# A gate-table store moved from ScalarE's queue to SyncE's, and the order in which its tiles are written

## The chip, the cores and the metric

The kernel runs on one core of a Trainium2 chip. Five engines work from their own instruction streams: PE (TensorE, matmuls), DVE (VectorE), ACT (ScalarE), POOL (GpSimd) and SP (SyncE, which here only starts transfers). They wait for each other through semaphores. Sixteen DMA engines move data between HBM and the on-chip memory (SBUF); PE writes its results to eight PSUM banks. The metric is the time of one execution in microseconds. One execution of the kernel before was recorded by the profiler, and all rows below are from it.

## What is computed

One layer of a streaming encoder on 512 tokens of width 1024 in float32: a mixing sub-layer (windowed attention beside a gated MLP), then a channel mixer of 16384 single-neuron experts. The change lies in the channel mixer:

```python
q = (xt @ w_query).reshape(T, PEER_HEADS, 2, D_HALF)
s = jnp.einsum('thpd,hpnd->thpn', q, sub_keys)
top_s, top_i = lax.top_k(s, PEER_TOPK)
cand = top_s[:, :, 0, :, None] + top_s[:, :, 1, None, :]
best_s, best_c = lax.top_k(cand.reshape(T, PEER_HEADS, 256), PEER_TOPK)
ids = (i1 * N_KEYS + i2)          # i1, i2: the two key numbers of each pick
gates = jax.nn.softmax(best_s, axis=-1)
a = jnp.einsum('tkd,td->tk', expert_down[idb], xb)
act = jax.nn.gelu(a) * gb
y = jnp.einsum('tk,tkd->td', act, expert_up[idb])
```

Each token picks 128 experts out of 16384 = 128 x 128 (first key number times 128 plus second).

## The kernel before

For 384 of the 512 tokens no expert is gathered. The kernel multiplies all 128 tiles of 128 experts with the tokens (`multiply_down`, lines 1604 to 1612, three float32r products for one float32 product), takes Gelu, multiplies by a gate that is zero where an expert was not picked, and multiplies with `peer_up` (`multiply_up`, line 1660). The last 128 tokens go another way: POOL gathers their rows by indirect DMA, and DVE does their dots.

The gates come from a table, `gates_dram[first key, second key, token]` in HBM. It is built in the **gate stage**, 24 turns of 16 tokens each (`TURNS`), from 494 us to 684 us of the profile. One turn on each engine:

- PE: `gate_products` twice (line 1635, u = 0 and 1, each in halves s = 0 and 1): for each token the product of two one-hot rows, a 128x128 matrix of gates, four tokens to a PSUM bank. Then `multiply_down` of one expert tile. The half s = 1 waits for ACT's and POOL's one-hot rows (`act_hot`, `pool_hot`).
- ACT: for u = 0 and 1 `gates_out` (line 852, two PSUM banks copied into `stage`), then `hot_rows` (line 843, a part of the one-hot rows of the next turn). Then `early` (line 780): Gelu of this turn's expert tile, and `down_hi` (line 768), which waits for the tile `down` that is multiplied two turns later and splits off its high part.
- DVE and POOL: the rest of the one-hot rows, and on DVE `down_lo` (line 1163), the low part of the split.
- SP: `next_down` (line 429) starts the 512 KB load of the tile two ahead once its buffer is free, `store_gel` (line 425) stores 192 KB of Gelu results for later.

A stretch of 4 turns (64 tokens, `CHUNK_T`) is a **chunk**; there are 6. The tile `stage` holds one chunk, 128 first keys x 64 tokens for each of 128 second keys on the partitions, and there are two of them. At the end of a chunk `store_chunk` (line 867) writes 4 MB to HBM in pieces of 256 bytes. It is issued by ACT, whose DMAs have a hardware queue of their own (q10 in the profile), while SP's go to q1. The last chunk is stored in four DMAs: 16 + 16 keys, which the first gate loads of the next stage wait for (`stored_part[0]`), then 30 and 66 keys (`stored_part[1]`).

After the gate stage comes the **round stage**, 41 rounds that run from 699 us to the end: two `multiply_down` and three `multiply_up` each, with gates and stored Gelu results loaded by SP. Its first `multiply_up` needs one loaded gate tile (`load_gate`, line 436) multiplied on DVE (`gele`, line 1309), split on ACT (`parts_hi`) and DVE (`parts_lo`).

Of the kernel before, what the change touches and what calls it, by code (L numbers as in the profile page):

```python
# [46 lines left out]
KEYS = 128  # L47
# [19 lines left out]
TB = 8  # L67
# [14 lines left out]
PER_HEAD, BETWEEN, TURNS = 2, 6, TD // (2 * TB)  # L82
IN_HEADS = PER_HEAD * PH
FIRST_G = IN_HEADS + BETWEEN
EARLY = FIRST_G + TURNS
ROUNDS = (TILES - EARLY) // 2
CHUNK_T = 64
CHUNKS = TD // CHUNK_T
TURNS_C = CHUNK_T // (2 * TB)
# [47 lines left out]
def build_block(nc, x, c, w_ada, b_ada, g_pre_mix, g_post_mix, g_pre_ffn, g_post_ffn, w_in, attn_sinks,  # L137
                sgu_norm, sgu_w, sgu_b, w_out, peer_query, peer_keys, peer_down, peer_up, down_t, keys_t, out):
    ctx = ExitStack()
    with ctx:  # L140
        def sem(name):
            return ctx.enter_context(nc.semaphore(name))
# [121 lines left out]
        stage = [r(f"stage{i}", [KEYS, CHUNK_T]) for i in range(2)]  # L264
# [23 lines left out]
        bank = [ctx.enter_context(nc.psum_tensor(f"bank{i}", [P, 512], F32)) for i in range(8)]  # L288
        gates_dram = nc.dram_tensor("gates_dram", [TILES, KEYS, TD], F32).ap()
# [15 lines left out]
        def one(view, n):  # L305
            return view[bass.ds(n, 1)].rearrange("o p m -> (o p) m")

        def one_down(n):
# [10 lines left out]
        stored = [sem(f"stored{i}") for i in range(2)]  # L319
# [7 lines left out]
        stored_part = [sem(f"stored_part{i}") for i in range(2)]  # L327
# [13 lines left out]
        act_h2, act_wq, act_q, act_sc, act_gexp, act_pick, act_g = (  # L341
            sem(n) for n in ("act_h2", "act_wq", "act_q", "act_sc", "act_gexp", "act_pick", "act_g"))
# [29 lines left out]
        def _(sp):  # L372
# [49 lines left out]
            def load_down(n, s):  # L422
                sp.dma_start(down[s][:], one_down(n)).then_inc(down_in[s], 16)

            def store_gel(n, s):
                sp.wait_ge(act_gelu, n + 1)
                sp.dma_start(one(gel_dram, n), gel[s][:]).then_inc(gel_out[s], 16)

            def next_down(n, s):
                sp.wait_ge(dve_dlo, n + 1)  # L430
                load_down(n + 2, s)
# [30 lines left out]
            for j, n in enumerate((0, EARLY, EARLY + 1)):  # L462
                load_up(n, j)

            with sp.Fori(0, TURNS // 2) as i:
                for s in range(2):
                    next_down(FIRST_G + 2 * i + s, s)
                    store_gel(FIRST_G + 2 * i + s, s)
            for s in range(2):
                sp.wait_ge(gel_out[s], 16 * (EARLY // 2))  # L470
            load_gel(0, 0)
# [173 lines left out]
        def _(act):  # L645
# [134 lines left out]
            def early(n, s, first=False):  # L780
                early_gelu(n, s, first=first)
                down_hi(n + 2, s)
# [69 lines left out]
            def gates_out(w, i, u):  # L852
                for s in range(2):
                    act.wait_ge(pe_g, 4 * (TURNS_C * w + i) + 2 * u + s + 1)
                    act.activation(
                        stage[w % 2][:, :, bass.ds(i * (2 * TB) + u * TB + 4 * s, 4)],
                        bank[1 + 2 * u + s][:].rearrange("p (t i) -> p i t", t=4),
                        ACT.Copy).then_inc(act_g, 1)

            def gates_turn(w, i, e, last=False):  # L860
                for u in range(2):
                    gates_out(w, i, u)
                    if not last:
                        hot_rows(2 * (TURNS_C * w + i) + u + 2, u)
                early(FIRST_G + TURNS_C * w + i, e)

            def store_chunk(w, keys_1, signal):
                act.dma_start(gates_dram[keys_1, :, w * CHUNK_T:(w + 1) * CHUNK_T].rearrange("i p t -> p i t"),
                              stage[w % 2][:, keys_1, :]).then_inc(signal, 16)

            for u in range(2):
                hot_rows(u, u)
# [2 lines left out]
            for w in range(CHUNKS):  # L875
                if w >= 2:
                    act.wait_ge(stored[w % 2], 16 * (w // 2))
                if w < CHUNKS - 1:
                    with act.Fori(0, TURNS_C // 2) as i:
                        for e in range(2):  # L880
                            gates_turn(w, 2 * i + e, e)
                else:
                    for i in range(TURNS_C):
                        gates_turn(w, i, i % 2, last=i == TURNS_C - 1)
                act.wait_ge(act_g, (w + 1) * (CHUNK_T // 4))
                if w < CHUNKS - 1:
                    store_chunk(w, slice(0, KEYS), stored[w % 2])
                else:
                    store_chunk(w, slice(0, 16), stored_part[0])
                    store_chunk(w, slice(EARLY, EARLY + 16), stored_part[0])  # L890
                    store_chunk(w, slice(16, EARLY), stored_part[1])
                    store_chunk(w, slice(EARLY + 16, KEYS), stored_part[1])


            def parts_hi(j, c, first=False):
# [821 lines left out]
```

## Time and profile before

| | |
|---|---|
| median of 3 runs | 1598.14 us (1596.62 to 1599.39) |
| the profiled execution's own time | 1596.62 us |
| its span | 1594.8 us |
| PE busy | 1488.6 us (93%) |
| DVE busy | 1194.6 us (75%) |
| ACT busy | 628.5 us (39%) |
| POOL busy | 680.8 us (43%) |
| one turn of the gate stage | 7.76 us |
| DMA moved | 390.55 MB |

The span is the time between the first and the last record; 1.8 us of the profiled execution lie around it. A turn's length is the distance between the starts of PE's gate products (563.31 and 571.07 us). In the names of the profile, `bank` is PSUM, `dhi` and `dlo` are the split tile of `peer_down`, `gel` the Gelu results, `gele` those loaded back from HBM. "SPq" and "ACTq" mark the issue of a DMA by that engine, which is not the transfer itself. The granted clock (PEclk) is 1.00 at 2.4 GHz and 0.50 at 1.2 GHz.

### The profile page before, as it was taken

How to read it: one execution, taken by the hardware profiler on the slowest of the kernel's cores; microseconds unless marked ns; L12 is line 12 of the kernel's file. 1: busy time of each engine (PE TensorE's matmuls, PEld its weight loads, DVE VectorE, ACT ScalarE, POOL GpSimd, SP SyncE). 2: the span in 40 equal slices, each digit the busy share in tenths (PEclk: the TensorE clock that was granted, in tenths of full speed). 3: DMA queues.
4: the chain of work that ended last, by engine and by line, in shares of the span. 5: the costliest groups of instructions: out<-in, count | busy, mean ns of one | idle time of the engine just before them, and what ended most of it. 6: DMA issues, size and time to landing. Idle time of an engine off the chain costs nothing.

```text
span 1594.8 us, 26301 instructions
## 1 busy us (share of the span) xinstructions
PE 1488.6 (93%) x7670; PEld 1277.6 (80%) x7670; DVE 1194.6 (75%) x2435; ACT 628.5 (39%) x1026; POOL 680.8 (43%) x715
## 2 busy tenths in 40 slices
PE   3999997998769999969999999999999999999994
PEld 3575545987659999958888888888888888888883
DVE  6546437799986788748787777778777787777777
ACT  1114324544346777623333333333333333333322
POOL 0000011566445666626444444455445444445461
PEclk9999998999979999989999999999999999999998
DMA  9962301332124799899999999998999999998984
GB/s 331 361 224 106 106 26 39 102 118 99 55 75 161 203 237 238 229 331 364 309 317 317 314 321 312 311 315 313 318 315 318 311 320 312 314 314 307 312 270 151
DMA packets 248575, 390.55 MB, mean 245 GB/s; under 512 B 119576, under 2 KB 165728, under 8 KB 248416
## 3 DMA queue, kind: packets, MB, share of 16 engines
q1 hardware_dynamic: 112704, 230.50, 42.4%
q0 software_dynamic: 36864, 134.23, 24.1%
q10 hardware_dynamic: 98976, 25.43, 7.0%
q8 instruction: 16, 0.26, 0.1%
q14 instruction: 15, 0.12, 0.0%
HBM read 353.80 MB, written 36.31 MB: 245 GB/s over the span
## 4 chain that ended last, share of the span: by engine, by line
PE 68%; DVE 9%; issue 4%; DMA 1%; ACT 1%; POOL 1%; DVEq 0%; ACTq 0%; POOLq 0%; SPq 0%
PE bank L1668 11%; PE bank L1667 10%; PE bank L1666 10%; PE bank L1609 10%; PE bank L1611 10%; PE bank L1610 10%; PE bank L1644 5%; DVE topi L1156 2%; DVE dlo L1165 1%; DVE top L1153 1%; DVE score L1160 1%; DMA gates_dram<-stage 1%; DVE pick L1176 1%; DVE bests L1153 1%; DMA rows_d<-in_peer_down,idx_d 0%
## 5 line engine op out<-in xcount | busy, mean ns | idle before, releaser
L1609 PE MATMUL bank<-h2hi,dhi 128*128 128x384 f32 x1024 | 348.1, 340 | 32.3 <-DVE dlo L1165 32.3
L1611 PE MATMUL bank<-h2hi,dlo 128*128 128x384 f32 x1024 | 345.1, 337 | 0.0
L1610 PE MATMUL bank<-h2lo,dhi 128*128 128x384 f32 x1024 | 344.6, 337 | 0.0
L1666 PE MATMUL bank<-uhi,ahi 128*128 128x512 f32 x768 | 302.9, 394 | 25.3 <-DVE ulo L1323 25.3
L1668 PE MATMUL bank<-uhi,alo 128*128 128x512 f32 x768 | 304.1, 396 | 0.0
L1667 PE MATMUL bank<-ulo,ahi 128*128 128x512 f32 x768 | 303.4, 395 | 0.0
L1609 PEld LDWEIGHTS bank<-h2hi,dhi 128*128 128x128 f32 x1024 | 194.3, 190 | 38.4 <-DVE dlo L1165 25.0
L610 POOL DMA_INDIRECT rows_u<-in_peer_up,idx_u x128 | 168.7, 1318 | 104.2 <-POOL idx_u L608 97.4
L1165 DVE TENSOR_TENSOR dlo<-down,dhi 128x1024 fp32r<-128x1024 f32 x128 | 179.0, 1399 | 45.4 <-ACT dhi L772 42.0
L1610 PEld LDWEIGHTS bank<-h2lo,dhi 128*128 128x128 f32 x1024 | 194.3, 190 | 4.2
L1611 PEld LDWEIGHTS bank<-h2hi,dlo 128*128 128x128 f32 x1024 | 194.0, 189 | 0.0
L1666 PEld LDWEIGHTS bank<-uhi,ahi 128*128 128x128 f32 x768 | 145.2, 189 | 56.5 <-issue 26.4
L610 POOL DMA_INDIRECT rows_d<-in_peer_down,idx_d x128 | 141.6, 1106 | 99.2 <-POOL idx_d L608 99.2
L1283 DVE SCALAR_TENSOR_TENSOR junk<-rows_d,h2nat 128x1024 f32<-128x1024 f32 x128 | 159.5, 1246 | 27.0 <-DVE y L1295 23.5
L1668 PEld LDWEIGHTS bank<-uhi,alo 128*128 128x128 f32 x768 | 145.1, 189 | 32.8
L1295 DVE SCALAR_TENSOR_TENSOR y<-rows_u,coef,y 128x1024 f32<-128x1024 f32 x128 | 164.0, 1281 | 7.7 <-DMA rows_u<-in_peer_up,idx_u 2.1
L1667 PEld LDWEIGHTS bank<-ulo,ahi 128*128 128x128 f32 x768 | 145.0, 189 | 30.4
L1323 DVE TENSOR_TENSOR ulo<-up,uhi 128x1024 fp32r<-128x1024 f32 x128 | 156.0, 1218 | 1.6 <-ACT uhi L901 1.6
L548 POOL TENSOR_TENSOR wqlo<-wq,wqhi 128x1024 fp32r<-128x1024 f32 x16 | 38.3, 2398 | 266.4 <-ACT wqhi L744 266.4
L608 POOL COPY idx_u<-ids 128x1 uint32 (+1 forms) x128 | 49.1, 384 | 223.8 <-DVE y L1295 223.4
L772 ACT ACTIVATE dhi<-down 128x1024 fp32r<-128x1024 f32 x128 | 134.6, 1053 | 20.5 <-DMA down<-in_down_t 20.4
L1309 DVE TENSOR_TENSOR gel<-gel,gate 128x384 f32<-128x384 f32 x84 | 47.2, 563 | 116.0 <-ACT gel L909 116.0
(203 smaller groups left out, 2196.6 us busy)
## 6 DMA issues: line engine op xcount, KB each, us to landing
down<-in_down_t SPq DMA_DIRECT2D x128, 512.0 KB
up<-in_peer_up SPq DMA_DIRECT2D x128, 512.0 KB, 5.0
ada<-in_w_ada SPq DMA_DIRECT2D x12, 2048.0 KB, 16.3
gate<-gates_dram SPq DMA_DIRECT2D x128, 192.0 KB
gates_dram<-stage ACTq DMA_DIRECT2D x5, 4096.0 KB, 25.3
gel_dram<-gel SPq DMA_DIRECT2D x46, 192.0 KB, 2.1
gele<-gel_dram SPq DMA_DIRECT2D x44, 192.0 KB
wq<-in_peer_query SPq DMA_DIRECT2D x16, 512.0 KB, 4.0
```

The lines of the kernel that those rows point to most:

```text
L610: return gp.indirect_dma_start(rows_[k][:], None, table[0], bass.IndirectOffsetOnAxis(ap=idx[k][:, 0:1], axis=0))
L772: act.activation(dhi[s][:], down[s][:], ACT.Copy).then_inc(act_dhi, 1)
L1165: ve.tensor_tensor(dlo[s][:], down[s][:], dhi[s][:].bitcast(F32), ALU.subtract).then_inc(dve_dlo, 1)
L1283: ve.scalar_tensor_tensor(out=junk[:], in0=rows_d[k][:], scalar=1.0, in1=h2nat[:], op0=ALU.mult, op1=ALU.mult, accum_out=dots[:, k:k + 1]) ...
L1295: ve.scalar_tensor_tensor(out=y[:], in0=rows_u[k][:], scalar=coef[:, k:k + 1], in1=y[:], op0=ALU.mult, op1=ALU.add).then_inc(dve_add, 1)
L1323: ve.tensor_tensor(ulo[j][:], up[j][:], uhi[j][:].bitcast(F32), ALU.subtract).then_inc(dve_ulo[j], 1)
L1609: pe.matmul(bank[7 * s][:, 0:TD], dhi[s][:, k, :], h2hi[:, k, 0:TD], start=k == 0, stop=False)
L1610: pe.matmul(bank[7 * s][:, 0:TD], dhi[s][:, k, :], h2lo[:, k, 0:TD], start=False, stop=False)
L1611: last = pe.matmul(bank[7 * s][:, 0:TD], dlo[s][:, k, :], h2hi[:, k, 0:TD], start=False, stop=k == KT - 1)
L1666: pe.matmul(got[:], ahi[j][:, tokens], uhi[j][:, half], start=first, stop=False)
L1667: pe.matmul(got[:], ahi[j][:, tokens], ulo[j][:, half], start=False, stop=False)
L1668: done = pe.matmul(got[:], alo[j][:, tokens], uhi[j][:, half], start=False, stop=last)
```

## The change

Two things are edited. The calls of `store_chunk` leave ACT's program and stand in SP's: SP's single loop over the 24 turns becomes six loops of 4 turns, and behind each SP waits for the chunk's last `gates_out` (`act_g`) and starts the store. And the copy in `gates_out` names its elements in another order: before, for each first key the four tokens (PSUM read in steps of 512 bytes, SBUF written in runs of four elements, 16 bytes); now, for each token all 128 first keys (PSUM read in a row, SBUF written one element every 256 bytes). The same values go to the same places.

```diff
--- before.py
+++ after.py
@@ -462,10 +462,22 @@
             for j, n in enumerate((0, EARLY, EARLY + 1)):
                 load_up(n, j)
 
-            with sp.Fori(0, TURNS // 2) as i:
-                for s in range(2):
-                    next_down(FIRST_G + 2 * i + s, s)
-                    store_gel(FIRST_G + 2 * i + s, s)
+            def store_chunk(w, keys_1, signal):
+                sp.dma_start(gates_dram[keys_1, :, w * CHUNK_T:(w + 1) * CHUNK_T].rearrange("i p t -> p i t"),
+                             stage[w % 2][:, keys_1, :]).then_inc(signal, 16)
+
+            for w in range(CHUNKS):
+                with sp.Fori(0, TURNS_C // 2) as i:
+                    for s in range(2):
+                        next_down(FIRST_G + TURNS_C * w + 2 * i + s, s)
+                        store_gel(FIRST_G + TURNS_C * w + 2 * i + s, s)
+                sp.wait_ge(act_g, (w + 1) * (CHUNK_T // 4))
+                if w < CHUNKS - 1:
+                    store_chunk(w, slice(0, KEYS), stored[w % 2])
+            store_chunk(CHUNKS - 1, slice(0, 16), stored_part[0])
+            store_chunk(CHUNKS - 1, slice(EARLY, EARLY + 16), stored_part[0])
+            store_chunk(CHUNKS - 1, slice(16, EARLY), stored_part[1])
+            store_chunk(CHUNKS - 1, slice(EARLY + 16, KEYS), stored_part[1])
             for s in range(2):
                 sp.wait_ge(gel_out[s], 16 * (EARLY // 2))
             load_gel(0, 0)
@@ -853,8 +865,8 @@
                 for s in range(2):
                     act.wait_ge(pe_g, 4 * (TURNS_C * w + i) + 2 * u + s + 1)
                     act.activation(
-                        stage[w % 2][:, :, bass.ds(i * (2 * TB) + u * TB + 4 * s, 4)],
-                        bank[1 + 2 * u + s][:].rearrange("p (t i) -> p i t", t=4),
+                        stage[w % 2][:, :, bass.ds(i * (2 * TB) + u * TB + 4 * s, 4)].rearrange("p i t -> p t i"),
+                        bank[1 + 2 * u + s][:].rearrange("p (t i) -> p t i", t=4),
                         ACT.Copy).then_inc(act_g, 1)
 
             def gates_turn(w, i, e, last=False):
@@ -863,10 +875,6 @@
                     if not last:
                         hot_rows(2 * (TURNS_C * w + i) + u + 2, u)
                 early(FIRST_G + TURNS_C * w + i, e)
-
-            def store_chunk(w, keys_1, signal):
-                act.dma_start(gates_dram[keys_1, :, w * CHUNK_T:(w + 1) * CHUNK_T].rearrange("i p t -> p i t"),
-                              stage[w % 2][:, keys_1, :]).then_inc(signal, 16)
 
             for u in range(2):
                 hot_rows(u, u)
@@ -882,14 +890,6 @@
                 else:
                     for i in range(TURNS_C):
                         gates_turn(w, i, i % 2, last=i == TURNS_C - 1)
-                act.wait_ge(act_g, (w + 1) * (CHUNK_T // 4))
-                if w < CHUNKS - 1:
-                    store_chunk(w, slice(0, KEYS), stored[w % 2])
-                else:
-                    store_chunk(w, slice(0, 16), stored_part[0])
-                    store_chunk(w, slice(EARLY, EARLY + 16), stored_part[0])
-                    store_chunk(w, slice(16, EARLY), stored_part[1])
-                    store_chunk(w, slice(EARLY + 16, KEYS), stored_part[1])
 
 
             def parts_hi(j, c, first=False):
```

On SP, the loop of the gate stage before, with what follows it (`down_98` and `down_99` are the two buffers of `down`, `gel_104` and `gel_105` those of `gel`):

```order
L465 UNCONDITIONAL_BRANCH
L465 ISA
L423 ISA [waits dve_dlo]
L423 DMA down_98<-in_down_t 128x1024
L427 ISA [waits act_gelu]
L427 DMA gel_dram<-gel_104 128x384
L423 ISA [waits dve_dlo]
L423 DMA down_99<-in_down_t 128x1024
L427 ISA [waits act_gelu]
L427 DMA gel_dram<-gel_105 128x384
L465 REGISTER_ALU
L465 COMPARE_AND_BRANCH
```

And after the change, the end of a chunk (the first four rows close its loop) and the beginning of the next:

```order
L427 ISA [waits act_gelu]
L427 DMA gel_dram<-gel_105 128x384
L470 REGISTER_ALU
L470 COMPARE_AND_BRANCH
L466 DMA gates_dram<-stage_154 128x128x64 [waits act_g]
L470 UNCONDITIONAL_BRANCH
L470 ISA
L423 ISA [waits dve_dlo]
L423 DMA down_98<-in_down_t 128x1024
L427 ISA [waits act_gelu]
L427 DMA gel_dram<-gel_104 128x384
```

The 4 MB store now stands ahead of the next tile's load in SP's stream. At the end of the last chunk SP's stream reads, after the change:

```order
L427 DMA gel_dram<-gel_105 128x384
L470 REGISTER_ALU
L470 COMPARE_AND_BRANCH
L466 DMA gates_dram<-stage_155 128x16x64 [waits act_g]
L466 DMA gates_dram<-stage_155 128x16x64
L466 DMA gates_dram<-stage_155 128x30x64
L466 DMA gates_dram<-stage_155 128x66x64
L440 DMA gele<-gel_dram 128x384 [waits gel_out1,gel_out0]
L437 DMA gate_156<-gates_dram 128x384 [waits stored_part0,stored1,stored0]
```

All four stores of the last chunk stand ahead of the loads with which the round stage begins; before, the row behind the loop was the load of `gele`.

## Rows read from the trace of the kernel before

**Rows 1.** The page, the chain that ended last, shares by engine.
```profile
PE 68%; DVE 9%; issue 4%; DMA 1%; ACT 1%; POOL 1%; DVEq 0%; ACTq 0%; POOLq 0%; SPq 0%
```

**Rows 2.** The page, DMA issues: count, KB each, median us from issue to landing.
```profile
gates_dram<-stage ACTq DMA_DIRECT2D x5, 4096.0 KB, 25.3
gel_dram<-gel SPq DMA_DIRECT2D x46, 192.0 KB, 2.1
```

**Rows 3.** Timeline of ACT's and SP's DMA issues: start, us, engine, line, work.
```profile
555.97 0.38 ACTq L868 DMA_DIRECT2D gates_dram<-stage  x1
...
556.40 0.35 SPq L427 DMA_DIRECT2D gel_dram<-gel  x1
557.29 0.34 SPq L423 DMA_DIRECT2D down<-in_down_t  x1
```

**Rows 4.** Timeline of ACT, one turn; in brackets the idle time before, and its releaser.
```profile
563.60 0.49 ACT L778 ACTIVATE gel<-bank 128x384 f32<-128x384 f32 x1 [2.16 <-PE bank L1611]
564.28 1.06 ACT L772 ACTIVATE dhi<-down 128x1024 fp32r<-128x1024 f32 x1 [0.19 <-DMA down<-in_down_t]
565.24 1.07 ACT L855 ACTIVATE stage<-bank 128x512 f32 x2
...
569.02 0.51 ACT L850 ACTIVATE onehot<-onehot,ones 128x256 f32<-128x256 f32 x1
571.27 0.49 ACT L778 ACTIVATE gel<-bank 128x384 f32<-128x384 f32 x1 [1.74 <-PE bank L1611]
```

**Rows 5.** Timeline of PE, gate products of the next turn.
```profile
571.07 3.73 PE L1644 MATMUL bank<-gated,onehot 128*128 128x128 f32 x32
```

**Rows 6.** Timeline of SP, DVE and ACT at the start of the kernel.
```profile
2.28 0.41 SPq L383 DMA_DIRECT2D ada<-in_w_ada  x1
2.73 2.37 SPq L387 DMA_DIRECT2D x<-in_x  x4
...
10.39 0.88 DVE L977 TENSOR_SCALAR part<-ada,c_col 128x512 f32<-128x512 f32 x2 [3.45 <-DMA ada<-in_w_ada]
...
11.67 1.06 ACT L652 ACTIVATE xn<-x 128x1024 f32<-128x1024 f32 x1 [7.31 <-DMA x<-in_x]
```

**Rows 7.** Windows: stretch, its length, PEclk, DMA share, GB/s, beside a store.
```profile
525.50:526.00 0.50, 1.00 0.11 24
...
528.50:529.00 0.50, 1.00 0.82 218
...
530.00:530.50 0.50, 1.00 0.77 137
...
534.50:535.00 0.50, 1.00 1.27 289
```

**Rows 8.** Chain of waits in order of time: start, us, what.
```profile
680.40 11.06 DMA gates_dram<-stage
691.54 3.80 DMA gate<-gates_dram
695.46 0.57 DVE gele L1309
...
698.93 0.77 PE bank L1666
...
700.97 0.43 PE bank L1667
...
704.67 0.23 PE bank L1668
```

**Rows 9.** Windows of PE: stretch, length, PE busy, PEclk, DMA share, GB/s.
```profile
689.00:699.00 10.00, 0.07 (x1) 0.50 1.16 310
699.00:702.00 3.00, 3.00 (x7) 0.50 1.10 360
```

**Rows 10.** Groups by line and form on ACT, 512 elements read from PSUM.
```profile
L855 ACT ACTIVATE stage<-bank 128x512 f32 x80 | 43.1, 587 | 0.0
...
L789 ACT ACTIVATE pqT<-bank 128x512 f32<-128x512 f32 x16 | 9.4, 590 | 24.4 <-PE bank L1556 24.4
```

## The prediction

> **What bounds the kernel now.** I read the page first. The chain that ended last is PE for 68% of the span, and DMA has only 1% of it [rows 1]. So a change in ScalarE's copies or in the queue of a store costs or saves nothing by itself; it counts only where it makes PE wait, or ends a wait of PE. I then looked at the gate stage turn by turn in the timelines. PE does not wait there; ACT does, 2.16 us for PE's result and 0.19 us for a tile in the turn shown [rows 4]. What PE can be made to wait for is ACT's one-hot rows, and in front of those in ACT's stream stands the wait for the tile `down`. So the question is when that load lands. The one long wait of PE is at the end of the stage: from the store of the first pieces of the last chunk (11.06 us) over the gate load (3.80 us) to the first `multiply_up` at 698.93 [rows 8].
>
> **The loads behind the store.** Before, the 4 MB store is issued at 555.97 on ACT's queue and the next tile's load at 557.29 on SP's [rows 3]; the load has landed by 564.28, when ACT stops waiting for it [rows 4], 7.0 us later, though the store takes 25.3 us [rows 2]. After the change both are on SP's queue, the store first. Whether a queue works in order is to be seen at the kernel's start: SP issues a 2 MB load at 2.28 and four 512 KB loads from 2.73 on. The 2 MB are there at 10.39, and the first 512 KB at 11.67 [rows 6]. So a load issued 0.45 us behind a large one lands only when that is through, 8.9 us after its own issue, and then within 1.3 us. I take this order for the store too.
>
> How long does the store take when nothing else is between? The windows beside a store [rows 7] show three speeds: 218 GB/s, 137 GB/s, and 289 GB/s. 4.19 MB take 19.2, 30.6 or 14.5 us by them. I take 218, which stands beside no tile load; 137 comes up only just ahead of a waiting load, 289 in stretches after one, and its packets overlap (share 1.27). A check: 25.3 us less three tiles and three Gelu stores (2.2 MB at about 400 GB/s, 5.5 us, estimated from the 1.3 us of 512 KB) leaves 19.8 us.
>
> Then, on the clock of rows 3: Gelu store at 556.40, chunk store at 556.8, its first data 1.1 us later (as before: the store four turns of 7.76 us earlier, issued at 524.9, moves its first data late in the slice from 525.5 [rows 7]), so 557.9; end of data 577.1; the tile 1.3 us later, 578.4; and 1.0 us for landing, since a Gelu store alone takes 2.1 us [rows 2] of which its data explain about half. The tile lands at 579.4 instead of 564.28.
>
> **What hides it, and what not.** ACT's stream behind that wait is: `dhi`, copies, one-hot rows of u = 0, copies, one-hot rows of u = 1, which end at 569.53, 5.25 us after `dhi` starts [rows 4]. PE needs the last of them for the last quarter of its gate products, at 571.07 + 3/4 of 3.5 = 573.7 (the 3.73 us less the tail of the last product) [rows 5]. So the tile may land 4.1 us late, by 568.4, for free (the rows of u = 0 have 4.5 us by the same working). It lands at 579.4: PE waits **11.0 us**. Queued behind ACT's wait are the copies that free PSUM banks and the Gelu, which have more time than the one-hot rows. On SP the later Gelu store and tile load are in the same queue; the tile lands about 2 us after the first, and ACT needs it only some 6 us after it goes on, so the second turn of a chunk waits for nothing more. The third and fourth find an empty queue: four turns bring 19.2 us of store and about 7.5 us of loads and Gelu stores, within 31 us. The stall comes once in each of 5 chunks.
>
> **The clock.** In the long wait PE's granted clock falls to 0.50 and stays there for the first 3 us of new work [rows 9]; matmuls of 512 columns start every 0.43 us there and every 0.23 us later [rows 8]. Some 3.3 us at this level cost 1.5 us. Before the change PE never stops in these 24 turns; after it, it stops 11 us in five of them. 5 x (11.0 + 1.5) = **62.5 us**.
>
> **The end of the stage.** All four stores of the last chunk are now ahead of the first loads of the round stage. On the clock of before: Gelu store at 680.56, its data and then 4.19 MB from about 682.4 on, 19.2 us, to 701.6; the loads of `gele` and the first gate tile 1.0 us, landing 1.0: 703.6, where DVE before starts at 695.46 [rows 8]. The steps from there to PE are unchanged, the clock is low there already before. **+8.1 us**. It is less if the store is faster: 3.4 us at 289 GB/s. POOL's first gathers wait for the store of the chunk before, which lands some 6 us sooner; they are off the chain.
>
> **The copies.** The read side can give nothing: `stage<-bank`, which reads PSUM in steps of 512 bytes, takes 587 ns, and `pqT<-bank`, which reads 512 elements in a row, 590 ns [rows 10]. The write side, one element every 256 bytes, no row of ACT shows. From the rows on either side: nothing, as the strided read costs nothing, or a doubled time per element. From 384 to 512 elements the copy grows from 0.49 to 0.587 us [rows 4, 10], 0.75 ns an element, so doubled is +0.38 us, +1.5 us a turn of four. That is hidden in a plain turn (2.35 us idle) but not in the five stalled ones, since the four copies lie between `dhi` and the one-hot rows: +7.7 us. I take zero, with the nearest row. The Trainium skill ("SBUF — State Buffer", section "Door 1: The DMA port swizzle") says that SBUF has lines of 16 bytes and that each access that crosses to a new line pays a penalty, without which four float32 in a row go free. By it the old order writes one line per run of four and the new one a line per element, so it speaks against this change; by it the sum would be 7.7 us higher at twice the time.
>
> Issuing the last four stores keeps ACT's stream busy before, but its next work comes behind `gele` at 695.46 [rows 8], so nothing is won by taking them away. SP has only loads to issue.
>
> **Sum.** 1596.6 (the profiled execution, 1.5 us under the median of the runs shown) + 62.5 + 8.1 = 1667.2 us; **1667** predicted.
>
> **Rivals.**
> - *The store holds nothing back.* The store and the loads interleave on SP's queue as they do across two queues. It decides as long as the tile lands within 11.1 us of its issue (557.29 to 568.4). For it: the tile takes 7.0 us beside the store today, so there is room. Against it: the loads in order [rows 6]. Then nothing in the stage moves, PE stays the bound, and the time is 1597, perhaps 1 to 3 us less at the stage's end, where the first pieces no longer share with a second queue: not slower. The Trainium skill ("DMA: Bandwidth & Descriptors", section "Issuing engines are not separate DMA queues") says that DMAs of all engines run on the same 16 DMA engines and interleave, and that issuing from several engines saves only the time of issue; by it the move would cost nothing, 1597. Rows 3 and 4 against rows 6 say that the queue matters: 7.0 us from issue to landing beside a store on the other queue, 8.9 behind half its bytes on its own.
> - *The store is quicker alone*, 289 GB/s all along: the tile lands 4.7 us earlier, stalls of 6.3 us with 0 to 1.5 us of low clock, and 3.4 us at the end: 1631 to 1639.
> - *The store is no quicker alone* than its 25.3 us today: the tile lands at 556.8 + 25.3 + 1.3 = 583.4, stalls of 15.0 us, 12 us at the end: 1596.6 + 5 x 16.5 + 12 = 1691. At 137 GB/s throughout, the other end, stalls of 22.4 us and 19.5 at the end: 1736.
> - *The scattered write is slow.* Doubled: 1667 + 7.7 = 1675. Tripled, +3.0 us a turn: 0.7 us more than a plain turn's idle time in 19 turns, 15.4 in the stalled ones: about 1696.
>
> **Chances.** Forecast 0.68 (its own range 1650 to 1685); quicker store 0.10; no quicker 0.10; slow write 0.05; nothing held back 0.07. The range to hold the time 8 times in 10 reaches from the quick store to above the slow one: 1632 to 1697. A measurement of this kernel tells 0.2%, 3 us, from no change. Only the case of nothing held back is not slower: 0.05 within 0.2%, 0.02 faster; slower 0.93.
>
> **What would show it.** Right: in the gate stage ACT's `dhi` waits for DMA about 15 us (now 0.19) in one turn out of four, five times; PE has five waits of about 11 us for ACT in L1644, and PEclk falls in each; turns without one stay at 7.76 us; the 4 MB store on SP's queue takes about 21 us from issue to landing; the first `multiply_up` starts 8 us later against the stage's last `multiply_down`; the copies still take 587 ns. Wrong: tile loads that land within 11 us of their issue while a store is under way, copies near 1 us, or a round stage whose length changes by more than a few us.

## The result, and the profile after

The changed kernel takes 1681.08 us (median of 4 runs, 1679.28 to 1682.18) against 1598.77 us (median of 4): 1.0516 times as long, 95% interval 1.0498 to 1.0534. The profiled execution took 1681.2 us, 84.6 more than that of before; 70.6 were forecast.

The page of the changed kernel, the chain that ended last and two DMA issues (count, KB each, median us from issue to landing), answering to [rows 1, 2]:

```profile
PE 58%; DVE 9%; DMA 7%; issue 5%; ACT 3%; SPq 2%; POOL 1%; ACTq 0%; DVEq 0%; POOLq 0%
...
gates_dram<-stage SPq DMA_DIRECT2D x5, 4096.0 KB, 21.1
gel_dram<-gel SPq DMA_DIRECT2D x46, 192.0 KB, 1.9
```

PE's share of the chain fell from 68% to 58%, DMA's rose from 1% to 7%, and SP's stream, which was nowhere before, has 2%. The store takes 21.1 us from issue to landing instead of 25.3: nothing shares with it now, and that is the trouble. The timeline of SP's issues around the first store (start, us, engine, line, work):

```profile
526.53 0.35 SPq L427 DMA_DIRECT2D gel_dram<-gel  x1
527.09 0.40 SPq L466 DMA_DIRECT2D gates_dram<-stage  x1
527.83 18.43 SPq L423 DMA_DIRECT2D down<-in_down_t  x1
...
557.80 0.34 SPq L427 DMA_DIRECT2D gel_dram<-gel  x1
...
572.12 0.34 SPq L427 DMA_DIRECT2D gel_dram<-gel  x1
```

And that of ACT behind it:

```profile
550.56 1.06 ACT L784 ACTIVATE dhi<-down 128x1024 fp32r<-128x1024 f32 x1 [16.35 <-DMA down<-in_down_t]
551.53 1.93 ACT L867 ACTIVATE stage<-bank 128x512 f32 x2
...
557.16 0.47 ACT L790 ACTIVATE gel<-bank 128x384 f32<-128x384 f32 x1
...
564.33 0.47 ACT L790 ACTIVATE gel<-bank 128x384 f32<-128x384 f32 x1
```

The tile load behind the store is started at 527.83; SP's stream is held in that issue for 18.43 us, and ACT gets the tile at 550.56, after a wait of 16.35 us where [rows 4] has 0.19. From the Gelu store to `dhi` it is 24.0 us (23.0 by the forecast's working). The chunk, from Gelu store to Gelu store four turns on, takes 572.12 - 526.53 = 45.6 us instead of 31.0. The copies `stage<-bank` are the second difference: two take 1.93 us here, and [rows 4] has 1.07.

PE in the same stretch, its timeline:

```profile
552.63 6.16 PE L1644 MATMUL bank<-gated,onehot 128*128 128x128 f32 x32 [11.28 <-ACT stage L867]
```

And windows of it (stretch, length, PE busy, PEclk, DMA share, GB/s):

```profile
541.00:543.50 2.50, 0.36 (x3) 1.00 0.92 217
543.50:552.60 9.10, 0.00 (x0) 0.50 0.83 232
552.60:557.00 4.40, 4.37 (x19) 0.50 0.00 0
```

PE waits 11.28 us for ACT, by name for the copy that frees a PSUM bank (`stage`, L867): PE goes on at 552.63, 1.1 us after the first of ACT's copies starts (551.53). Then PE runs at the lower clock for another 4.4 us, busy for 4.37 of them: its 32 gate products take 6.16 us instead of 3.73 [rows 5]. In the first window the store alone moves 217 GB/s, the 218 that the forecast took [rows 7]. Five such waits make 58.2 us, by PE's waits (engine, line, waited for: us in total, times, longest):

```profile
PE bank L1644 <- ACT stage L867: 58.2, 5, 12.1
PE bank L1666 <- DVE ulo L1323: 37.1, 3, 25.4
```

The second row holds the wait at the end of the stage, 25.4 us where PE waited 14.9. The chain of waits there, answering to [rows 8]:

```profile
753.68 0.39 SPq L466
754.12 4.47 SPq L466
...
765.01 9.87 SPq L440
774.99 3.38 DMA gate<-gates_dram
...
781.96 0.77 PE bank L1666
```

Four stores are issued, each held back by the one ahead; then the issue of the small `gele` load holds SP's stream for 9.87 us, and only at 774.99 is the gate load started, which takes 3.38 us.

**Where the 84.6 us are**, by the Gelu stores that mark the stage on SP. The first chunk ends at 525.36 before and 526.53 after: 1.2 us, ahead of any store. From there to the last Gelu store (680.56 before, 753.12 after) it is 155.2 and 226.6: **71.4 us** for five stores, 14.3 each. From there to the first `multiply_up` 18.4 and 28.8: **10.5 us**. What is left, 1.5 us, lies in the round stage. The 1.2 and 1.5 are of the size by which runs of one kernel differ (2.8 us between those of before; the first chunk ends anywhere between 525.1 and 526.7 in the traces of this document), and were not pursued.

### The profile page after: what moved, and what is told of

The parts are those of the page before. It is cut to its first block, busy times and chain, and to the rows that moved or that the text cites. A ratio compares the mean times of both kernels' runs of the same rounds, so it can differ in the third digit from the quotient of the medians.

```text
span 1679.4 us, 26306 instructions
## 1 busy us (share of the span) xinstructions
PE 1506.0 (90%) x7670; PEld 1291.8 (77%) x7670; DVE 1194.8 (71%) x2435; ACT 663.1 (39%) x1026; POOL 679.2 (40%) x715
## 4 chain that ended last, share of the span: by engine, by line
PE 58%; DVE 9%; DMA 7%; issue 5%; ACT 3%; SPq 2%; POOL 1%; ACTq 0%; DVEq 0%; POOLq 0%
PE bank L1668 10%; PE bank L1667 10%; PE bank L1666 10%; PE bank L1609 8%; PE bank L1611 8%; PE bank L1610 8%; DMA down<-in_down_t 7%; PE bank L1644 2%; ACT stage L867 2%; DVE topi L1156 1%; DVE dlo L1165 1%; DVE top L1153 1%; SPq L466 1%; DVE score L1160 1%; SPq L440 1%
## 5 line engine op out<-in xcount | busy, mean ns | idle before, releaser
L1644 PE MATMUL bank<-gated,onehot 128*128 128x128 f32 x768 | 101.8, 294 | 58.4 <-ACT stage L867 58.2
L1644 PEld LDWEIGHTS bank<-gated,onehot 128*128 128x128 f32 x768 | 98.7, 208 | 61.7 <-ACT stage L867 59.8
## 6 DMA issues: line engine op xcount, KB each, us to landing
gates_dram<-stage SPq DMA_DIRECT2D x5, 4096.0 KB, 21.1
```

What stands on the lines that cost most here:

```text
L1644: last = pe.matmul(bank[1 + 2 * u + s][:, k * P:(k + 1) * P], onehot2[u][:, 4 * s + k, :], gated1[u][:, 4 * s + k, :], start=True, stop=True)
```

## The experiments

The kernel before was timed anew beside each group of runs, and a ratio is to its median there: 1597.33 us beside e1, e2, e3 and e5, 1598.00 beside e4, e7 and e8, 1597.20 beside e9 and e10.

### One half of the change each

`e1_store_only` has the store on SP and the copies as before; in `e2_copy_only` the store stays on ACT and the copies are written in the new order.

```diff
--- e1_store_only (against the changed kernel)
-                        stage[w % 2][:, :, bass.ds(i * (2 * TB) + u * TB + 4 * s, 4)].rearrange("p i t -> p t i"),
-                        bank[1 + 2 * u + s][:].rearrange("p (t i) -> p t i", t=4),
+                        stage[w % 2][:, :, bass.ds(i * (2 * TB) + u * TB + 4 * s, 4)],
+                        bank[1 + 2 * u + s][:].rearrange("p (t i) -> p i t", t=4),
--- e2_copy_only (against the kernel before: the same four lines the other way round)
```

> The store moved to SP's queue, the copies in the order of before. Theory: each 4 MB store holds the tile load behind it (24.0 us from the Gelu store to the tile in the changed kernel, 19.9 of them more than PE can do without), and the copies' longer time is exposed only where ACT is late behind that load. Then a chunk grows by 12.0 us of wait and 1.5 us of low clock, 13.5 instead of 14.55, the end by 10 us: 1597 + 67.5 + 10 = 1675 us, copies 587 ns. Rival 1: the slow copies are hidden everywhere, so the move alone makes the whole loss: 1681. Rival 2: the slow copies are exposed with their full four times 0.5 us in each stalled turn and the lower wait of the forecast holds: 1667.

Measured: 1676.02 us against 1597.33, ratio 1.0487 (1.0469 to 1.0504). SP's timeline:

```profile
526.53 0.35 SPq L427 DMA_DIRECT2D gel_dram<-gel  x1
...
570.86 0.34 SPq L427 DMA_DIRECT2D gel_dram<-gel  x1
```

And ACT's:

```profile
550.31 1.06 ACT L784 ACTIVATE dhi<-down 128x1024 fp32r<-128x1024 f32 x1 [16.09 <-DMA down<-in_down_t]
...
555.45 0.47 ACT L790 ACTIVATE gel<-bank 128x384 f32<-128x384 f32 x1
```

And PE's waits:

```profile
PE bank L1644 <- ACT stage L867: 53.5, 5, 10.9
```

The tile arrives as in the changed kernel (550.31), but the four copies behind ACT's wait are done 1.7 us sooner, ACT's Gelu runs at 555.45 instead of 557.16, and the chunk takes 570.86 - 526.53 = 44.3 us instead of 45.6. By the same division as above, the five stores cost 66.7 us (13.3 each) and the end 9.6 us (from the last Gelu store at 748.43 to the first `multiply_up` at 776.40: 28.0 us against 18.4). So the move alone makes 78.7 us by the medians, and 1676.02 is 1 us above the theory's 1675. The theory's 13.5 us a chunk is right as a sum, not in its parts: PE waits 10.7 us where it had 12.0 (its "19.9" still holds the 7.9 us that a tile takes in the kernel before), and the products behind the wait take 2.6 us more (6.31 us in this trace) where it had 1.5. Rival 2's 1667 falls. Rival 1's 1681 is 5 us off, and the two ratios' intervals still touch; the traces tell them apart, with a chunk of 44.3 against 45.6 us.

> The copies in the new order (one element every 256 bytes), the store on ACT's queue as before. Theory: a copy takes 1.1 us instead of 0.59, a turn's four copies 2.0 us more, and ACT has 2.35 us idle in a turn of 7.76, so it stays hidden: 1597 to 1600, within 0.2% of before. Rival: ACT's one-hot rows come too late for PE now that the tile load is used as soon as it lands (0.2 to 0.7 us of waits beside each store), and every turn beside a store grows by 0.3 us or more: 24 turns, 1604 or above.

Measured: 1597.75 us against 1597.33, ratio 1.0001 (0.9992 to 1.0011). The group of the copies, by line and form (count, busy us, mean ns):

```profile
L855 ACT ACTIVATE stage<-bank 128x512 f32 x80 | 79.5, 1098 | 0.0
```

And one turn in ACT's timeline:

```profile
564.13 0.49 ACT L778 ACTIVATE gel<-bank 128x384 f32<-128x384 f32 x1 [0.68 <-PE bank L1611]
...
571.80 0.49 ACT L778 ACTIVATE gel<-bank 128x384 f32<-128x384 f32 x1 [0.31 <-PE bank L1611]
```

A copy takes 1.098 us instead of 0.587, and no cost can be measured: ACT's idle time before the Gelu shrinks from 2.16 and 1.74 us [rows 4] to 0.68 and 0.31. The medians alone do not settle whether the two edits add up (alone 0.4 and 78.7 us, together 82.3, with intervals that touch); the traces say that they do not, as PE's five waits grow from 53.5 to 58.2 us. The slow copies cost where the store has made ACT late: there ACT works through a turn in 7.17 us (557.16 to 564.33 in the changed kernel), where it needs 7.76 - 2.35 = 5.4 with the old ones [rows 4], and catches up with PE more slowly. By the stage's Gelu stores that is 71.4 - 66.7 = 4.7 us in all.

### Is it the order in the queue?

`e3_load_first` starts the same DMAs from the same stream with the next tile's load ahead of the store; `e5_loads_on_act` keeps the store on SP and moves the tile loads to ACT's queue; `e4_quarters` cuts the store in four and lets one tile load through between them. All three have the old copies.

```diff
--- e3_load_first (against e1_store_only, SP)
+            next_down(FIRST_G, 0)
             for w in range(CHUNKS):
-                with sp.Fori(0, TURNS_C // 2) as i:
-                    for s in range(2):
-                        next_down(FIRST_G + TURNS_C * w + 2 * i + s, s)
-                        store_gel(FIRST_G + TURNS_C * w + 2 * i + s, s)
+                if w < CHUNKS - 1:
+                    with sp.Fori(0, TURNS_C // 2) as i:
+                        for s in range(2):
+                            store_gel(FIRST_G + TURNS_C * w + 2 * i + s, s)
+                            next_down(FIRST_G + TURNS_C * w + 2 * i + s + 1, 1 - s)
     ... (the last chunk: the same order, without a load behind its last turn)
                 sp.wait_ge(act_g, (w + 1) * (CHUNK_T // 4))
     ...
```

> As e1_store_only, but SP starts the next tile's load ahead of the chunk's store instead of behind it; only the order of two DMAs in one stream changes. Theory (a queue works in order): that tile lands in time, and the one after it, issued a turn later, lands about 24 us after the store's issue where ACT needs it 7.8 us later than the first: the wait falls from 12 to about 4.5 us a chunk, with less low clock: 1597 + 5 x 5 + 10 = 1632. Rival (the store slows all loads that run beside it, whatever their place): no change against e1_store_only, 1667 to 1681.

Measured: 1638.47 us, ratio 1.0257 (1.024 to 1.0275). Exchanging two neighbouring DMAs brings back 37.6 of 78.7 us.
SP's timeline:

```profile
526.30 0.34 SPq L423 DMA_DIRECT2D down<-in_down_t  x1
526.85 0.40 SPq L466 DMA_DIRECT2D gates_dram<-stage  x1
533.61 12.80 SPq L427 DMA_DIRECT2D gel_dram<-gel  x1
546.67 0.51 SPq L423 DMA_DIRECT2D down<-in_down_t  x1
```

ACT's:

```profile
533.34 1.05 ACT L791 ACTIVATE dhi<-down 128x1024 fp32r<-128x1024 f32 x1
...
551.22 1.06 ACT L791 ACTIVATE dhi<-down 128x1024 fp32r<-128x1024 f32 x1 [10.12 <-DMA down<-in_down_t]
```

And PE's waits:

```profile
PE bank L1651 <- ACT stage L874: 22.8, 5, 4.9
```

The tile started at 526.30 is there at 533.34 without a wait. The next one cannot even be issued before 546.67, since the Gelu store ahead of it is held 12.80 us in its issue; ACT waits 10.12 us for it, and PE 4.6 us a chunk (22.8 in five). The expectation of 1632 had the wait right, 4.5 us, and the low clock too small: by the Gelu stores (525.75 to 713.02) the five chunks cost 32.1 us, 9.3 more than PE's waits, where 2.5 were expected. The end costs 8.3 us (713.02 to the first `multiply_up` at 739.64: 26.6 us against 18.4), less than the expected 10.

```diff
--- e5_loads_on_act (against e1_store_only)
 SP, in the loop of the gate stage:
-                        next_down(FIRST_G + TURNS_C * w + 2 * i + s, s)
 ACT:
+            def act_load(n, s):
+                act.wait_ge(dve_dlo, n - 1)
+                act.dma_start(down[s][:], one_down(n)).then_inc(down_in[s], 16)
     ... (in gates_turn)
-                early(FIRST_G + TURNS_C * w + i, e)
+                n = FIRST_G + TURNS_C * w + i
+                early_gelu(n, e)
+                if not last:
+                    act_load(n + 3, 1 - e)
+                down_hi(n + 2, e)
     ... (ahead of the loop over the chunks)
+            act_load(FIRST_G + 2, 0)
```

> As e1_store_only, but in the gate stage the tile loads are issued by ACT, on its own queue, behind its Gelu: store and tile loads are on two queues again, the other way round. Theory (only the shared queue costs): the tiles land about 7 us after their issue, PE waits for none of them, and what stays is the later start of the round stage, whose first loads still stand behind the stores on SP's queue: 1597 + 8 to 11 = 1606. Rival (SP's queue or SP's stream is unfit for the store, or the store's share of the DMA engines is what holds loads): 1660 or above.

Measured: 1608.91 us, ratio 1.0073 (1.0056 to 1.009). PE's waits of this line:

```profile
PE bank L1674 <- DVE ulo L1331: 34.7, 3, 25.9
```

PE has no wait for ACT in the gate stage any more. The same 4 MB from the same stream of SP, with the tiles on the other queue, cost only the stage's end: the rival falls. That tile loads and store share SP's stream and its queue is the cause. Each of the two engines has one stream and one queue, and the loads changed both, so this run does not say how much of a tile's delay comes from the held issue (18.4 of the 22.7 us from issue to `dhi` in the changed kernel) and how much from the order of the data.

```diff
--- e4_quarters (against e1_store_only, SP)
             for w in range(CHUNKS):
-                with sp.Fori(0, TURNS_C // 2) as i:
-                    for s in range(2):
-                        next_down(FIRST_G + TURNS_C * w + 2 * i + s, s)
-                        store_gel(FIRST_G + TURNS_C * w + 2 * i + s, s)
+                for t in range(TURNS_C):
+                    next_down(FIRST_G + TURNS_C * w + t, t % 2)
+                    store_gel(FIRST_G + TURNS_C * w + t, t % 2)
+                    if w and t < TURNS_C - 1:
+                        store_chunk(w - 1, slice(32 * (t + 1), 32 * (t + 2)), stored[(w - 1) % 2])
                 sp.wait_ge(act_g, (w + 1) * (CHUNK_T // 4))
                 if w < CHUNKS - 1:
-                    store_chunk(w, slice(0, KEYS), stored[w % 2])
+                    store_chunk(w, slice(0, 32), stored[w % 2])
     ... (the waits for stored[0] and stored[1] count four stores a chunk)
```

> As e1_store_only (all on SP's queue), but the store of a chunk goes out in four pieces of 1 MB, one at the chunk's end and one behind each of the next three turns. Theory (the queue works in order, so a tile waits only for the bytes ahead of it): 1 MB takes 4.8 us, a tile lands about 8.5 us after its issue, within the 11 us that PE can do without: no wait in the stage, 8 to 11 us at its end: 1606. Rival (each store start blocks SP or the queue for a fixed time): with four starts a chunk the loss is as large as that of e1_store_only or larger, 1660 or above.

Measured: 1610.46 us, ratio 1.0082 (1.0066 to 1.0097).
SP's timeline:

```profile
556.53 0.43 SPq L466 DMA_DIRECT2D gates_dram<-stage  x1
557.01 4.31 SPq L423 DMA_DIRECT2D down<-in_down_t  x1
...
564.87 4.25 SPq L423 DMA_DIRECT2D down<-in_down_t  x1
```

And ACT's:

```profile
565.00 1.06 ACT L785 ACTIVATE dhi<-down 128x1024 fp32r<-128x1024 f32 x1 [1.01 <-DMA down<-in_down_t]
```

Each tile load is held 4.3 us by the quarter ahead of it, against 18.4 by the whole store. ACT waits 1.0 us for it, which PE does not notice. The loss follows the bytes that stand ahead of a load, not the number of stores (whether bytes or pieces count is not separated, as every piece has 256 bytes). PE's waits have one of this size left:

```profile
PE bank L1667 <- DVE ulo L1324: 36.0, 3, 26.9
```

What is left in e4 and e5 is the stage's end: PE's longest wait there is 26.9 and 25.9 us against 14.9. Why it is 1.4 to 2.4 us longer than in e1 (24.5) was not tried.

### What makes the scattered copy slow

`e6_ladder` is the kernel before with another pattern of writing in each chunk, and ACT's loop over the turns written out. It ran once. The first four patterns put the gates in wrong places of the table, so its output is not the layer's; the number and size of instructions and transfers are kept.

```diff
-                    act.activation(
-                        stage[w % 2][:, :, bass.ds(i * (2 * TB) + u * TB + 4 * s, 4)],
-                        bank[1 + 2 * u + s][:].rearrange("p (t i) -> p i t", t=4),
-                        ACT.Copy).then_inc(act_g, 1)
+                    flat, j = stage[w % 2][:].rearrange("p k t -> p (k t)"), 4 * i + 2 * u + s
+                    got = bank[1 + 2 * u + s][:]
+                    if w in (0, 1, 2, 3):
+                        S = (1, 2, 4, 16)[w]
+                        dst = flat.rearrange("p (a n b) -> p a n b", b=S, n=512)[:, j // S, :, j % S]
     ... (chunk 4: runs of two elements, .rearrange("p i (h t) -> p h i t", h=2); chunk 5: the new order)
+                    act.activation(dst, got, ACT.Copy).then_inc(act_g, 1)
```

> The store on ACT's queue; each of the six chunks writes its copies into the stage tile in another pattern, chunk by chunk: elements in a row; every 8 bytes; every 16 bytes; every 64 bytes; runs of two elements 256 bytes apart; single elements 256 bytes apart. The first four put the gates in places where they do not belong, so the output is not the reference's; all instructions and transfers keep their number and size. PSUM is read in a row in all but the fifth. Theory 1 (lines of 16 bytes, two elements in a line go at full speed): 0.59, 0.59, 1.1, 1.1, 0.59, 1.1 us a copy. Theory 2 (only the large step costs): 0.59 in the first four, 1.1 in the last, something between in the fifth. Theory 3 (any element not behind the one before costs double): 0.59, then 1.1 for every other, about 0.85 for runs of two.

Measured (the run took 1597.2 us), the group of the copies in a stretch inside each chunk, in this order: 497 to 522 us, 530 to 555, 562 to 586, 593 to 617, 624 to 648, 655 to 679 (count, busy us, mean ns):

```profile
L866 ACT ACTIVATE stage<-bank 128x512 f32<-128x512 f32 x14 | 7.5, 587 | 0.0
...
L866 ACT ACTIVATE stage<-bank 128x512 f32<-128x512 f32 x12 | 6.8, 623 | 0.0
...
L866 ACT ACTIVATE stage<-bank 128x512 f32<-128x512 f32 x13 | 13.2, 1116 | 0.0
...
L866 ACT ACTIVATE stage<-bank 128x512 f32<-128x512 f32 x12 | 11.7, 1082 | 0.0
...
L866 ACT ACTIVATE stage<-bank 128x512 f32<-128x512 f32 x12 | 6.7, 614 | 0.0
...
L866 ACT ACTIVATE stage<-bank 128x512 f32<-128x512 f32 x13 | 12.9, 1103 | 0.0
```

In a row 587 ns; every 8 bytes 623; every 16 bytes 1116; every 64 bytes 1082; pairs 256 bytes apart 614; single elements 256 bytes apart 1103. Theory 1 holds in all six, to 6%; theory 2 falls with 16 bytes, theory 3 with 8. Two elements in succession within 16 bytes are enough for nearly full speed; once no two are, how far the next one lies does not matter (steps between 8 and 16 bytes, and runs that straddle a stretch of 16, were not tried). It is the rule that the forecast weighed and priced at zero (the Trainium skill, "SBUF — State Buffer", section "Door 1: The DMA port swizzle"); the trace agrees with it, and the price is 0.5 us on 512 elements, about 1.0 ns each.

### Can the stage's end be shortened?

The wait of 14.9 us at the stage's end is in the kernel before too. Four versions of that kernel, with the store on ACT and the old copies (lines only in part):

```diff
--- e7_small_first (ACT)
-                    store_chunk(w, slice(0, 16), stored_part[0])
-                    store_chunk(w, slice(EARLY, EARLY + 16), stored_part[0])
+                    store_chunk(w, slice(0, 4), stored_part[0])
+                    store_chunk(w, slice(EARLY, EARLY + 4), stored_part[0])
     (the two later pieces begin at 4 and EARLY + 4)
--- e8_late_gathers: e7, and on POOL ahead of the first gather
+            gp.wait_ge(stored_part[0], 32)
--- e9_rest_later: e8, and on ACT ahead of the two later pieces
+                    act.wait_ge(gate_in[0], 16)
--- e10_gathers_only: the kernel before with the line of e8 alone
```

> The kernel before (store on ACT, old copies) with the first two pieces of the last chunk cut from 16 to 4 keys each, 256 KB in all instead of 1 MB, the rest in the two later pieces. Theory: the chain's 11.06 us from the store to the gate load is mostly the time of 1 MB beside POOL's gathers; a quarter of it lands some 5 us sooner and the round stage starts 4 to 5 us sooner: 1593. Rival 1: the issue of the stores or the Gelu store landing (at 685.9 in the kernel before) takes over: 1 to 5 us. Rival 2: the other 3.75 MB, waited for behind the first round, now come too late and take it back: 1598 or more.

Measured: 1597.42 us, ratio 0.9996 (0.9987 to 1.0005). The chain of waits:

```profile
682.19 14.81 ACTq L868
...
697.05 0.09 ACT ahi L899
```

And SP's timeline:

```profile
686.51 1.65 SPq L437 DMA_DIRECT2D gate<-gates_dram  x3
```

The gate loads start at 686.51, 5 us sooner than in the kernel before, but ACT is held in the issue of the large pieces until 697.0, and its split of the first gate tile waits for that. Rival 1's first half is what happened.

> As e7_small_first, and POOL starts its first gathers only when those two pieces have landed. Theory: the gathers (2 MB, issued from 676 on) share the DMA engines with the pieces and with the last Gelu store; without them the pieces land 1 to 2 us sooner still: 1591 to 1592. Rival: the gathers now run beside the gate loads instead and delay them as much, 1593 or more.

Measured: 1592.60 us, ratio 0.9966 (0.9954 to 0.9978), the one version that beats both kernels: by 5.4 us, 0.34%, small but outside the interval. The chain of waits:

```profile
681.06 2.86 DMA gates_dram<-stage
684.00 6.12 DMA gate<-gates_dram
690.24 0.57 DVE gele L1310
```

And ACT's timeline:

```profile
681.06 8.23 ACTq L869 DMA_DIRECT2D gates_dram<-stage  x3
```

With POOL's gathers out of the way the two small pieces take 2.86 us, and ACT's issue of the rest 8.2 us instead of 16.2, so it is free before the gate tile is.

> The kernel before with one edit: POOL starts its first gathers only when the first two pieces (16 keys each, 1 MB) have landed. Theory: the 11.06 us of these pieces were long through the gathers beside them; without those 1 MB takes 4.8 us of data and 2 to 3 of start and landing, so the round stage starts 3 to 4 us sooner: 1594.5. Rival: the cut to 256 KB was what e8 gained by, and the gathers alone give nothing: 1597 to 1598.

Measured: 1596.18 us, ratio 0.9992 (0.9982 to 1.0001): too small to tell from nothing. In its profile the first pieces take 6.79 us instead of 11.06 and the wait of PE 12.5 us instead of 14.9, so its mechanism is there, but the gate load beside the gathers grows from 3.80 to 5.67 us. Each of the two edits alone gives nothing that can be measured; e8 needs both.

> As e8_late_gathers, and ACT issues the two large pieces of the last chunk only when the first gate tile has landed. Theory: in e8 the gate load takes 6.1 us because 3.75 MB of 256-byte pieces run beside it, and 3.0 to 3.8 us without; PE's wait falls from 9.0 to about 6 us: 1589.5. Rival: the large pieces, started some 5 us later, land too late for the second round's gate loads, or the low clock after the wait eats the rest: 1592.6 or more.

Measured: 1602.49 us, ratio 1.003 (1.0018 to 1.0042), slower than before. The cause is neither of the rival's two, as ACT's timeline shows:

```profile
681.72 19.63 ACTq L869 DMA_DIRECT2D gates_dram<-stage  x3
701.39 0.52 ACT L901 ACTIVATE ahi<-gele 128x384 fp32r<-128x384 f32 x1 [18.74 <-issue]
```

ACT, which waits for the gate tile in front of two issues, is then held in them until 701.4, and its split of that same tile comes 10.6 us later than in e8 (690.83). The gate load itself took 2.45 us, less than the theory's 3.0 to 3.8.

## Why the forecast was right, and where its terms were off

- **The queue works in order.** Right in what it says of the time, and shown by e3, e4 and e5: the loss goes with what stands ahead of a load in its queue. Incomplete in the mechanism: the forecast had the load issued at once and its data waiting behind the store's. In the trace the issue itself is held, 18.43 us, until 546.26, and the tile is used 4.3 us after that. [rows 6] did not show it: there four loads behind one of 2 MB are issued in 2.37 us. How much the order of the data would do alone is not separated (e5).
- **218 GB/s for the store alone.** Right: 217 in the windows after, and 21.1 us from issue to landing. The rivals of a quicker and of an equally slow store fall.
- **When the tile lands.** 23.0 us after the Gelu store by the working, 24.0 measured.
- **What PE can do without.** The stall was put at 11.0 us; the waits of PE are 10.7 us with the old copies (e1: 53.5 in five) and 11.6 in the changed kernel (58.2 in five). That 11.0 and 10.7 agree so well is in part luck. The forecast had PE stop for the one-hot rows of the last quarter, 4.1 us of slack, with a tile 15.1 us late. In e1 the tile is 15.9 us late (23.8 us behind the Gelu store, 7.9 before), and PE stops ahead of its first product, for the copy that frees its bank, which has 571.07 - 565.83 = 5.2 us of slack [rows 4, 5]: 15.9 - 5.2 = 10.7. By the one-hot rows it would have been 15.9 - 4.1 = 11.8 us; it is not, because the products behind the first wait run at half speed: from 551.91 to 556.00 PE is busy without a pause (2.09 and 2.00 us in two windows of e1).
- **The low clock.** Mis-sized: 1.5 us a stall were taken from [rows 9]. PE's gate products behind the wait take 6.2 to 6.3 us instead of 3.73, 2.5 us more. The level stays at 0.50 for 4.4 us of new work here and for some 3 in [rows 9], though PE is as busy in the one stretch (4.37 of 4.40 us) as in the other (3.00 of 3.00). Why it lasts longer stays open. Five times 1.0 us.
- **The stage's end.** Mis-sized: 8.1 us forecast, 9.6 in e1 and 10.5 in the changed kernel. The working let the gate load stand in the queue ready behind the stores and land 2.0 us behind their last byte. It cannot be started: SP's stream is held in the issue of `gele` until 774.9, and the load needs another 3.4 us from there.
- **The copies.** The step that failed. "I take zero, with the nearest row": the nearest row showed a strided read of PSUM, and said nothing on a strided write of SBUF. The copy takes 1.1 us (e2, e6). The bound of the doubled time was the right one, 7.7 us at the sum; measured, the slow copies add 4.7 us in the stage (3.6 us by the two medians' differences from before, whose intervals touch). That they are hidden in a plain turn was right (e2). "Copies near 1 us" stood in the forecast as a sign of being wrong, and the sign is there; the rival that had them, put at 0.05, is true beside the forecast's own mechanism, and its 1675 is nearer to 1681.08 than 1667 is.
- **"The store holds nothing back"** is refuted by the result; the rule that DMAs of all engines interleave on the same 16 DMA engines (the Trainium skill, "DMA: Bandwidth & Descriptors", section "Issuing engines are not separate DMA queues") holds for two queues, where a tile lands 7.0 us behind its issue beside a store [rows 3, 4], and not for two DMAs in one, where it takes 22.7. That a second issuing engine saves only the time of issue is not so here: e5 and e1 differ by 67 us (1608.91 and 1676.02).

Together, on the division of the result: 62.5 us were forecast for the five stores and 71.4 measured, of which e1 gives 66.7 to the move; 8.1 for the end and 10.5 measured. The time falls inside the forecast's own 1650 to 1685, but near its upper end: the low clock, the end, the copies and the tile's landing were all put too small, and nothing measured made up for them except the 1.1 us of slack at each wait.

## What to carry to other kernels

A large store of small pieces belongs on a queue on which nothing waits that is needed soon; before moving a DMA, list what stands behind it in the new queue, and compare the time it takes alone with how late each of those may land. Where it has to share, cut it so that the piece ahead of a load is shorter than the load's slack (e4). When an engine on the chain issues many-piece DMAs, its next instruction is late by their length, so put the issue where the engine has nothing to do (e7, e9). Price an access pattern by a row with the same side strided, not by the other side.

## What the runs showed of the hardware that I had not expected

- The issue of a DMA directly behind one of many small pieces holds the issuing engine: 18.43 us behind 16384 pieces of 256 bytes, 4.31 us behind 4096, about 1.1 ns a piece either way. It is no fixed price of the issue: in e3 the next DMA came 6 us later and was held 12.80 us, so that it was through 19.6 us after the store's issue, as against 19.2 in the changed kernel. With other transfers beside it it is longer: 14.81 us in e7, where fewer than half the pieces stood ahead. The store's own issue takes 0.4 us. The forecast had SP's stream free and only the data in order.
- A write of ScalarE to SBUF costs 1.1 us instead of 0.59 for 512 float32 when successive elements lie 16 bytes or more apart, and no more at 256 bytes than at 16. Reading PSUM every 512 bytes costs nothing: 587 against 590 ns [rows 10].
- A cost that is hidden can come out beside another: the slow copies cost nothing that can be measured alone and 4.7 us beside the stalls.
